# A hybrid diffusion step: front by token chunk, convolution between gated units, norm inside the values, router in column groups

### Which function is being tuned?

```python
sh1, sc1, g1, sh2, sc2, g2 = split(silu(cond) @ w_ada + b_ada, 6)   # cond: one row for latent, one for context
h = rms_norm(x) * (1 + sc1) + sh1
u = h @ w_in                      # conv value | conv gate | q | k | v | g_a | g_b
v = depthwise_conv31(u_val * sigmoid(u_gate)) + dw_b
conv = silu(layer_norm(v)) @ w_conv_pw
attn = neighbourhood_attention(q, k, v, cached_k, cached_v, rpb) @ w_attn_o   # context tokens: plain attention
x = x + g1 * ((sigmoid(g_a) * conv + sigmoid(g_b) * attn) @ w_out)
h = rms_norm(x) * (1 + sc2) + sh2
aff = softmax(h @ w_router)       # 16 experts, each takes its top tokens
x = x + g2 * expert_choice_swiglu(h, aff)
y = rms_norm(x)                   # and the new keys and values of the context tokens
```

### What does the change do?

The tokens are loaded ahead of the modulation tiles, which get eight buffers. The sums of squares are shared by VectorE and ScalarE, and the deviation is taken for each token chunk. A chunk is turned ahead of every second modulation tile, and the second stage of a tile is issued after the first stage of the next. The first four channels' groups are modulated after six of the eight tiles, the others after the eighth. The taps of the convolution stand between the products of the gated units on VectorE. The LayerNorm, the turned keys and the first scores stand between the tiles of values, which use two banks in place of six. The router's eight products go to four column groups of 32, and a product with a summing matrix turns the logits and adds the four parts. Most hardware loops are written out.

```diff
+            for s in range(3):
+                x_rows = A["x_sample"][0, 512 * s:512 * s + 512] if s < 2 else A["x_prompt"][0]
+                sp.dma_start(xin[:, 4 * s:min(4 * s + 4, NT), :], x_rows.rearrange("(t p) d -> p t d", p=P)).then_inc(x_in[s], 16)
+            for s in range(8):
                 ada_load(s, 256 * s)
...
+            pe.wait_ge(dw_ok, 1)
             for s in range(8):
...
+                if s in (0, 2, 4):
+                    turn(xin, s // 2, xs1, t1_ready, t1_act, t1_dve, 0)
+                pe.wait_ge(ws_in[s], 32)
+                if s >= 4:
+                    pe.wait_ge(ada_copied, s - 1)
+                ada(s, 4 + s % 4)
+                if s:
+                    ada_turn(4 + (s - 1) % 4, s)
+            ada_turn(7, 8)
             for half in range(2):
                 if half:
                     pe.wait_ge(u_free, 15)
...
+                                    if half == i == jj == h == 0:
+                                        pe.wait_ge(h_dve if k % 2 else h_act, 4 * tc + k // 2 + 1)
...
+            for tc in range(3):
+                gated_unit(0, tc)
+            taps(0, 0, 10)
+            gated_unit(1, 0)
+            taps(0, 10, 18)
+            gated_unit(1, 1)
+            taps(0, 18, 24)
+            gated_unit(1, 2)
+            taps(0, 24, TAPS)
+            taps(1, 0, 1)
+            gated_unit(2, 0)
+            taps(1, 1, 9)
+            gated_unit(2, 1)
+            taps(1, 9, 14)
+            gated_unit(2, 2)
+            taps(1, 14, 24)
+            gated_unit(3, 0)
+            taps(1, 24, TAPS)
+            taps(2, 0, 1)
+            gated_unit(3, 1)
+            taps(2, 1, 6)
+            gated_unit(3, 2)
+            taps(2, 6, TAPS)
+            taps(3, 0, TAPS)
...
+            for n in range(20):
+                jj, t = divmod(n, NT)
+                if n == 0:
+                    channel_sums()
+                if n in (2, 4, 6):
+                    channel_squares((n - 2) // 2)
+                if n in (9, 10):
+                    turn_new_keys(n - 9)
+                if 11 <= n <= 14:
+                    turn_cached_keys(n - 11)
+                if n == 17:
+                    pe.wait_ge(kc_done, 4)
+                    pe.wait_ge(ln_std, 3)
+                    scores_local(0)
+                    scores_context(0)
...
+                if n >= 2:
+                    pe.wait_ge(v_done, n - 1)
+                for k in range(KD):
+                    last = mm(bank[6 + n % 2][:, 0:256], hT[:, k, P * t:P * t + P], ws[jj][:, k, :], k == 0, k == KD - 1)
...
-                    last = mm(bank[tc][0:NE, 0:n], wr[:, k, :], h2T[:, k, t0:t0 + n], k == 0, k == KD - 1)
+                    g = 32 * (k % 4)
+                    last = mm(bank[tc][g:g + 32, 0:n], wr[:, k, :], h2T[:, k, t0:t0 + n], k < 4, k >= 4)
...
-                last = tr(bank[3][:, NE * t:NE * t + NE], lgT[:, P * t:P * t + P], NE)
+                last = mm(bank[3][:, NE * t:NE * t + NE], lgT[:, P * t:P * t + P], sel, True, True)
```

More of the change, by code:

```diff
@@ L126, in backbone @@
         ws = [at(R + 2048 * i, KD, 256) for i in range(4)]
+        ws += [at(o, KD, 256) for o in (CONV, CONV + 2048, Q, Q + 2048)]
         sg = at(R + 8192, 2, 512)
-        sq = [at(R + 7168, KC, 512), at(R + 2048, KC, 512)]
+        sq = [at(R + 7168, KC, 512), at(R + 4096, KC, 512)]
         rs = at(GLU + 2944, T)
@@ L200, in backbone @@
         dw = const(KC, TAPS)
-        wr = const(KD, NE)
+        wr, sel = const(KD, 32), const(NE)
         ss, std, rstd = const(NT), const(NT), const(NT)
@@ L229, in backbone @@
         affT_scr = affT[:, 0:D]
-        lgT = affT[0:NE, :]
+        lgT = affT
         C += T
@@ L256, in backbone @@
         wo_in = [sem(f"wo_in{q}") for q in range(KD // 2)]
-        ws_in = [sem(f"ws_in{i}") for i in range(4)]
+        ws_in = [sem(f"ws_in{i}") for i in range(4)] + wo_in
         wm_in = [sem(f"wm_in{i}") for i in range(2)]
@@ L266, in backbone @@
         mod1_ok, mod2_ok = sem("mod1_ok"), sem("mod2_ok")
-        sq1, std1, xs1 = sem("sq1"), sem("std1"), sem("xs1")
+        sq1, sq1_act, std1, xs1 = sem("sq1"), sem("sq1_act"), sem("std1"), sem("xs1")
         t1_ready, t1_act, t1_dve = sem("t1_ready"), sem("t1_act"), sem("t1_dve")
@@ L381, in ada_load @@
                     sp.dma_start(ws[s][:, k0:k0 + 4, :], w_ada[:, k0:k0 + 4, ds(n0, 2 * P)]).then_inc(ws_in[s], 16)
-            for s in range(4):
+            for s in range(3):
+                x_rows = A["x_sample"][0, 512 * s:512 * s + 512] if s < 2 else A["x_prompt"][0]
+                sp.dma_start(xin[:, 4 * s:min(4 * s + 4, NT), :], x_rows.rearrange("(t p) d -> p t d", p=P)).then_inc(x_in[s], 16)
+            for s in range(8):
                 ada_load(s, 256 * s)
[L385 to L391, removed]
+            sp.wait_ge(pads, 1)
+            sp.dma_start(wr[:, :, 0:NE], A["w_router"][0].rearrange("(k p) n -> p k n", p=P)).then_inc(wr_in, 16)
             sp.wait_ge(rpb_zero, 1)
@@ L400, in _ @@
             for j in range(8):
-                sp.wait_ge(ada_ready, 5 + j % 2)
+                if j < 2:
+                    sp.wait_ge(ada_ready, 1 + j)
                 if j >= 2:
@@ L408, in _ @@
                     n = 8 + 2 * j + a
-                    sp.wait_ge(ada_ready, n - 1)
+                    sp.wait_ge(ada_ready, n - 1 if j else 3 + a)
                     ada_load(2 + a, 256 * n)
@@ L430, in _ @@
             load_bias(0)
+            sp.wait_ge(ln_var, 3)
             sp.dma_start(kraw, A["cache_ctx_k"][0, 0].rearrange("(t p) h d -> p t (h d)", p=P)).then_inc(kraw_in, 16)
@@ L435, in _ @@
             sp.wait_ge(v_done, 20)
-            sp.dma_start(O["state_v"][0, 0].rearrange("(t p) h d -> p t (h d)", p=P), vtok[:, 8:10, :]).then_inc(state_out, 16)
-            sp.wait_ge(ln_var, 2)
+            sp.dma_start(O["state_v"][0, 0].rearrange("(t p) h d -> p t (h d)", p=P), vtok[:, 8:10, :]).then_inc(y_out, 16)
             sp.dma_start(vc, A["cache_ctx_v"][0, 0].rearrange("(t p) h d -> p t (h d)", p=P)).then_inc(vc_in, 16)
@@ L445, in _ @@
             sp.wait_ge(tg_dve, NG_DVE)
-            sp.wait_ge(state_out, 32)
+            sp.wait_ge(state_out, 16)
+            sp.wait_ge(y_out, 16)
             def wm_load(s, n0):
@@ L455, in _ @@
             for tc in range(3):
-                with sp.Fori(0, 3) as i:
+                for i in range(0, 3):
                     for s in range(2):
@@ L523, in _ @@
                 sp.dma_start(dst, yo[:, t, :]).then_inc(y_out, 16)
-            sp.wait_ge(y_out, 16 * NT)
+            sp.wait_ge(y_out, 16 * NT + 16)
             for tc, (_, n) in enumerate(TOK):
@@ L538, in _ @@
             nc.gpsimd.memset(eps_zero[0:1, :], 0.0).then_inc(rpb_zero, 1)
+            nc.gpsimd.memset(wr, 0.0)
             nc.gpsimd.memset(glu, 0.0).then_inc(pads, 1)
@@ L649, in ada_turn @@
                 for half in range(2):
-                    last = mm(bank[b][:, 256 + 2 * half:258 + 2 * half], modrow[:, b - 6, P * half:P * half + P],
+                    last = mm(bank[b][:, 256 + 2 * half:258 + 2 * half], modrow[:, b % 2, P * half:P * half + P],
                               csum, True, True)
@@ L678, in _ @@
                     pe.wait_ge(u_free, 15)
-                with pe.Fori(0, 2) as i:
+                for i in range(0, 2):
                     for jj in range(2):
-                        pe.wait_ge(ws_in[jj], i * 32 + (96 + 64 * half))
+                        pe.wait_ge(ws_in[jj], i * 32 + (64 + 64 * half))
                         for tc, (t0, n) in enumerate(TOK):
                             pe.wait_ge(qk_free if half else u_free, i * 6 + (3 * jj + tc + 1))
-                            pe.wait_ge(h_act, 4 * (tc + 1))
-                            pe.wait_ge(h_dve, 4 * (tc + 1))
                             for h in range(2):
                                 for k in range(KD):
+                                    if half == i == jj == h == 0:
+                                        pe.wait_ge(h_dve if k % 2 else h_act, 4 * tc + k // 2 + 1)
                                     last = mm(bank[2 * tc + h][:, 0:n], ws[jj][:, k, P * h:P * h + P], hT[:, k, t0:t0 + n],
@@ L693, in _, with channel_sums, channel_squares @@
                             if tc < 2:
-                                pe.wait_ge(ws_in[2 + tc], i * 64 + (128 * half + 32 * jj + 96))
+                                pe.wait_ge(ws_in[2 + tc], i * 64 + (128 * half + 32 * jj + 64))
                                 pe.wait_ge(ada_copied, i * 4 + (8 * half + 2 * jj + tc + 9))
                                 ada(2 + tc, 6 + tc)
[L698 to L724, removed]
+            def channel_sums():
+                pe.wait_ge(conv_done, 1)
+                pe.wait_ge(qk_free, 15)
+                for tc, (t0, n) in enumerate(TOK):
+                    c0 = CONV_AT[tc]
+                    for k in range(KC):
```

(218 more changed lines are left out.)

6 lines of the change are left out of this document (removed).

### Where does the old version spend its time?

One profiled execution on the slowest core, in us unless ns is written; L12 is line 12 of the kernel. 1 busy time (PEld: TensorE's weight loads), 2 busy tenths in 40 slices (PEclk: granted clock), 3 DMA queues, 4 the chain that ended last, 5 costly groups with the idle time before them and its releaser, 6 DMA issues.

```text
span 2873.1 us, 49953 instructions
## 1 busy us (share of the span) xinstructions
PE 2705.0 (94%) x21599; PEld 2016.7 (70%) x21599; DVE 1711.3 (60%) x2017; ACT 1248.0 (43%) x1772; POOL 184.8 (6%) x175
## 2 busy tenths in 40 slices
PE   5999998999899999966999999999999999999994
PEld 3555585666566687735777877787778777887783
DVE  4008886676323234455667676767677676767674
ACT  3000015555212123233555565555556565655554
POOL 0000001110000000000001110111011101110000
PEclk9999998999999999977999999999999999999997
DMA  7222212100333354173888887988788878988884
GB/s 251 76 85 74 73 47 52 17 1 1 88 88 88 88 152 172 72 234 132 263 285 283 285 276 270 298 278 283 269 295 284 281 269 283 296 279 273 281 281 163
DMA packets 457489, 543.50 MB, mean 189 GB/s; under 512 B 26305, under 2 KB 409388, under 8 KB 457291
## 3 DMA queue, kind: packets, MB, share of 16 engines
q1 hardware_dynamic: 449610, 519.60, 55.4%
q0 software_dynamic: 7680, 20.98, 3.3%
HBM read 513.27 MB, written 27.28 MB: 188 GB/s over the span
## 4 chain that ended last, share of the span: by engine, by line
PE 90%; DVE 5%; ACT 2%; DMA 1%; SPq 1%; issue 1%; POOL 0%; DVEq 0%; ACTq 0%; POOLq 0%
PE bank L624 85%; PE bank L627 5%; ACT arena L1176 1%; DVE arena L1529 1%; ACT arena L1174 1%; DVE arena L1695 0%; DMA arena<-in_w_ada 0%; DVE arena L1694 0%; DVE arena L1827 0%; DVE arena L1697 0%; DVE arena L1539 0%; SPq L387 0%; DVE slot_lo L1757 0%; SPq L381 0%; DMA yacc<-arena 0%
## 5 line engine op out<-in xcount | busy, mean ns | idle before, releaser
L624 PE MATMUL bank<-arena 128*64 128x128 f32 (+8 forms) x3696 | 756.2, 417 | 64.2 <-ACT arena L1176 14.1
L1757 DVE TENSOR_TENSOR slot_lo<-slot,e_hi 128x2048 fp32r<-128x2048 f32 x256 | 579.3, 2289 | 167.1 <-ACT e_hi L1315 163.3
L624 PEld LDWEIGHTS bank<-arena 128*128 128x128 f32 (+4 forms) x3696 | 433.8, 166 | 346.6 <-issue 242.4
L1315 ACT ACTIVATE e_hi<-slot 128x2048 fp32r<-128x2048 f32 x256 | 481.5, 1917 | 2.0 <-DMA xhat<-arena 2.0
L624 PE MATMUL bank<-e_hi,xe_hi 128*128 128x512 f32 x1024 | 418.0, 408 | 0.0
L624 PE MATMUL bank<-e_hi,xe_lo 128*128 128x512 f32 x1024 | 404.7, 395 | 0.0
L624 PE MATMUL bank<-slot_lo,xe_hi 128*128 128x512 f32 x1024 | 400.3, 391 | 0.0
L624 PE MATMUL bank<-slot,arena 128*32 128x128 f32 (+1 forms) x10240 | 365.0, 297 | 5.6 <-DVE arena L1767 2.8
L624 PEld LDWEIGHTS bank<-slot,arena 128*32 128x32 f32 x10240 | 286.2, 111 | 72.5 <-issue 33.9
L1761 DVE TENSOR_TENSOR slot_lo<-slot,e_hi 128x2048 fp32r<-128x2048 f32 x128 | 289.1, 2292 | 77.8 <-ACT e_hi L1317 77.8
L627 PE MATMUL bank<-arena 128*128 128x128 f32 (+4 forms) x1423 | 208.0, 280 | 56.0 <-DVE arena L1703 25.4
(11 more groups left out here) (185 smaller groups left out, 2530.0 us busy)
## 6 DMA issues: line engine op xcount, KB each, us to landing
slot<-in_w_gate_e SPq DMA_DIRECT2D x128, 1024.0 KB, 5.7
slot<-in_w_up_e SPq DMA_DIRECT2D x128, 1024.0 KB, 9.0
slot<-in_w_down_e SPq DMA_DIRECT2D x128, 1024.0 KB, 6.8
arena<-in_w_in SPq DMA_DIRECT2D x68, 512.0 KB, 5.1
arena<-in_w_ada SPq DMA_DIRECT2D x48, 512.0 KB, 4.7
arena<-in_w_conv_pw SPq DMA_DIRECT2D x24, 256.0 KB, 5.5
arena<-in_w_attn_o SPq DMA_DIRECT2D x24, 256.0 KB, 5.3
yacc<-arena SPq DMA_DIRECT2D x10, 512.0 KB, 2.6
```

Source lines behind the costliest of these rows:

```text
L624: return nc.tensor.matmul(out, lhsT, rhs, start=start, stop=stop)
L1315: A_(halves(e_hi[c % 2])[:, :, rows4, :], halves(slot[q])[:, :, rows4, :], ACT.Copy).then_inc(ehi_ok, 1)
L1757: V_.tensor_tensor(halves(slot_lo[q])[:, :, rows4, :], halves(slot[q])[:, :, rows4, :], halves(e_hi[c % 2])[:, :, rows4, :].bitcast(F32), ...
```

### How long did it take before?

| what | value |
| --- | --- |
| median time | 2873.04 us |
| profiled execution, its own time | 2874.83 us |
| its span in the profile | 2873.1 us |
| TensorE busy | 2705.0 us, 94% |
| VectorE busy | 1711.3 us, 60% |
| ScalarE busy | 1248.0 us, 43% |
| chain that ended last | TensorE 90%, VectorE 5%, ScalarE 2% |

### What happened to the run time?

Run time went down by 1.3%.

The changed kernel took 2836.64 us (median of four runs, 2833.41 to 2837.73), against 2872.43 us for the kernel before: a ratio of 0.9873, 95% interval 0.9857 to 0.9889, or 35.8 us less. The best estimate was 2846, so the gain was 9 us larger than forecast, at the lower edge of the range.

A forecast was written before the change was run, and what follows sets the result against it. The prediction took TensorE, busy 94% of the span, as the bound; its terms, -13 + 12 - 15 - 11 = -27 us, gave 2846 us, range 2836 to 2858.

The forecast's parts named there:

- 12 us lost at the convolution: Gated units, before the queries: TensorE stands idle waiting for all twelve products of the convolution on VectorE, 12 us lost.
- other three terms: Gains forecast outside the convolution: 13 us before the projections, 15 us among the values, 11 us ahead of the top-k.
- The lag: Gated units, first to fourth column's last product: VectorE needs about 126 us for taps and products, TensorE 115.
- Front: Kernel start: tokens loaded first and half the modulated channels start the projections near 51 us, not 64.47; 13 us gained.
- Norm and first scores: Between values and first turned weights: 41.5 us becomes about 26 us of TensorE without waits among the values; 15 us gained.
- the sum: Whole kernel: the forecast's four terms added, -13 + 12 - 15 - 11 = -27 us.
- Router: Logits ahead of the top-k: 8.04 + 10.49 us fall to near 7.5 with column groups; 11 us gained.

### Why the forecast had the right side and too small a gain

**Main cause of the measured 35.8 us.** TensorE loses less time in three places: the front ends earlier, the waits between the values and the first turned weights are filled, and the router's products are shorter. With the norm, the turned keys and the first scores put back behind the values, and the values on six banks, the kernel took 2852.88 us, 16.2 more than the changed kernel; with the old front 2846.31, 9.7 more; with the router's products in one group of rows 2846.29, 9.7 more. Together that is 35.6 us. That this meets the 35.8 so closely is partly luck, since the runs of one kernel lie up to 4 us apart. The convolution between the gated units gains nothing by itself: with the norm and the scores put back, the stretch from the last value to the first turned weights took 42.0 us, where it took 41.5 in the kernel before. It makes the place among the values free, since the norm reads its result, and it is free of cost only because its taps are written out with constant addresses: with the same taps addressed and waited for through a loop's register the kernel took 2844.93 us, 8.3 more.

**The step that failed: 12 us lost at the convolution.** The forecast priced each tap with the gap that the loop of the kernel before had, 1.76 us from start to start, and so had TensorE stand idle for 12 us ahead of the queries. In the changed kernel the queries wait 1.0 us, where the kernel before waited 1.2, and the columns of gated units take 152.9 us where they took 153.6. The 0.18 us gap was priced as part of a tap. It belongs to the old form: 21.7 us of idle time in 120 taps before, 4.0 us after. With only the addresses put back into a register the gap was 20.8 us in 120 taps and TensorE waited 8.5 us; with only the waits taken against the register it was 4.0 us and 1.0 us. So the error was to carry a start-to-start time over a change of form that the diff showed. The forecast's other three terms add up to 39 us, near the 35.8 measured.

The lag was also too large in itself. The forecast set 126 us of VectorE's work, from the last product of the first column of gated units to the last of the fourth, against 115 us of TensorE's, which makes 11, not 12. With addresses and waits through a register TensorE waited 8.2 us, as VectorE took some 120 us there: a group's first tap took 0.96 us, a tap right behind a product had no gap, and a product moved the next tap by 0.60 or 0.33 us and not by up to 0.69.

The Trainium skill, page "VectorE: DVE Perf Modes", section "The DRAIN you can't avoid", says that eight copies in a row took the same time with a semaphore after each as with one after the last. By that rule the waits in the chain should be nearly free. The trace agrees for constant addresses, with waits on constants and against a register alike (0.03 us a tap). The 0.18 us with register addresses came with the addresses and not with the waits.

**Front: 13 us forecast.** The projections started at 51.44 us, near the 51 that were forecast, and TensorE's last wait there, 2.9 us, was for the weights from memory. Over these 51.4 us the DMA engines moved 302 GB/s and were 93% busy. The trace shows 13.0 us; putting the old front back cost 9.7 us of the median.

**Norm and first scores: 15 us forecast.** The stretch from the first value to the first merge product shrank by 17.5 us in the trace, and putting the work back behind the values cost 16.2. From the first value to the first turned weights the kernel before took 111.3 us (369.06 to 480.36) and the changed one 93.6 (355.22 to 448.86). The values alone are 69.3 us, so the added work costs 24 us of TensorE rather than the 26 of the sum. In the last 25 us of that stretch the granted clock was 1.00; between the last value and the first turned weights of the kernel before it was 0.77. What the clock gave by itself was not measured.

**Router: 11 us forecast.** From the first logits to the first expert product the traces show 84.5 and 72.6 us, 11.9 less; putting the products back into one group cost 9.7. The products went from 8.04 + 10.49 to 1.93 + 2.79 us, 4.7 us together where the forecast had 7.5. The sum left out the summing matrix, which took 2.40 us where the ten turns took 0.79. These two misses have opposite signs, so that the 11 came close is partly luck. The Trainium skill, page "TensorEngine Tiling (Array Packing)", section "Overview", gives up to four times for a small dimension of 32 or less. The trace agrees in the second time of each pair: 10.49 to 2.79 us, at a granted clock of 1.00 in both kernels, is 3.8 times. The first, 8.04 to 1.93, is 4.2 times, but at granted clocks of 0.87 and 0.98.

**Not in the sum.** The merge took 2.1 us more and the output projection 3.3 us more in the profiled execution. At the start of the output projection TensorE's granted clock was 0.54 over 18.6 us, where it was 0.82 before; it had no steady work there in either kernel (14.8 and 13.5 us busy). The profiles of the six edited kernels show 0.54 there too, five times, and 0.73 with the router's products in one group of rows, so it is not chance of one execution; of the kernel before there is one profile. In those six profiles the stretch from the reload of the tokens to the first logits took from 141.3 to 143.6 us, so part of the 3.3 us changes from run to run. Why the clock was lower stays open, and the other loops that the change writes out were not undone by themselves. Summed over the traces, 13.0 + 0.8 + 0.1 + 17.5 + 11.9 + 1.2 - 2.1 - 3.3 = 39.1 us; the medians lie 3.3 us nearer to each other.

### What carries over to other kernels?

Read the gap ahead of an instruction separately from its length, and ask what in the program makes it before you carry it into a new order; a loop's register in the operands was worth 0.15 us for each dependent VectorE instruction here. An engine that is idle for a hundred microseconds beside the bound one can take a long chain early, but what pays is what the bound engine may then do inside its steady work. Where parts add up on one in-order engine, undo each by itself: here the three losses came to 35.6 us of a gain of 35.8, a closer match than the spread of the runs warrants.

### What was not expected of the hardware?

A wait against a register's value cost nothing (4.0 us of gaps in 120 taps, as with constants), while an address from a register cost 0.15 us a tap, and only where the tap waits for the one just ahead: behind a product in between there was no gap. And the granted clock at the start of the output projection differed between the two kernels (0.82 and 0.54) at nearly the same busy time (13.5 and 14.8 us of 18.6).
